# A hybrid decoder block on eight cores: key rows projected before their norm, one angle table, six tiles loaded at once, queries ahead of the conv

### What is the reference?

```python
h = rms_norm(x, g_mix)                       # x: (4, 4096, 1024)
z = h @ w_in                                 # 5192 columns
u_conv, q, k, v, qi, ki, wi, gc, ga = split(z)
q, k, qi, ki = (apply_rope(t, cos, sin) for t in (q, k, qi, ki))
y_conv = conformer_conv(u_conv, ...)         # GLU, 31 taps along the rows, LayerNorm, silu, @ w_conv_out
y_attn = dsa_attention(q, k, v, qi, ki, wi * idx_scale) @ w_attn_out   # top 256 keys by indexer score
x = x + (sigmoid(gc) * y_conv + sigmoid(ga) * y_attn) @ w_o
x = x + hier_moe(rms_norm(x, g_ffn), ...)    # group top 1, expert top 2 of 4
out = rms_norm(x, g_final)
```

### What was edited?

- In the key stage ScalarE still squares each row tile for its sum of squares, but then copies it to bf16 unscaled. GpSimd turns the sum into the scale (mean, then the power -0.5). VectorE applies the scale as it ropes K and the indexer's key together, out of two neighbouring PSUM banks, and ScalarE as it copies V. V has one PSUM bank instead of two; the transposed rows have three buffers instead of two.
- One table of sines and cosines for all 32 blocks is made in stage one, by VectorE between the turned tiles of rounds 0 and 1, and serves both stages. The key rows come in an order in which a core's own block of each pair is first; the causal mask follows it.
- The first six row tiles of stage one have buffers of their own and are loaded without a wait.
- In each round the query units stand ahead of the first two gates and the conv, and the conv's statistics come after gate 6 instead of after gate 3. The last round does four gates ahead of the conv and its statistics after the last gate; the small sign products move there from the key stage.
- The key weights come as one packed array, cast into SBUF during stage one. The first three key tiles are loaded and normed (squared and copied) at the end of stage one. Only the constant columns of V are set. The waits for stage one's stores move to the end of the key stage.

```diff
@@ own_plan
-        plan += [("G", r, 0), ("G", r, 1), ("C", r, 0), ("C", r, 1)]
         if r + 1 < NR:
             plan += [("W", r + 1)] + [("Q", r + 1, s, h) for s in range(2) for h in range(2)]
-            plan += [("G", r, 2), ("G", r, 3), ("ST", r)]
-            plan += [("G", r, g) for g in range(4, 8)]
+            plan += [("G", r, 0), ("G", r, 1), ("C", r, 0), ("C", r, 1)]
+            plan += [("G", r, g) for g in range(2, 7)] + [("ST", r), ("G", r, 7)]
             plan += [("QT", r + 1, 0), ("QT", r + 1, 1)]
         else:
-            plan += [("G", r, g) for g in range(2, 6)] + [("ST", r), ("G", r, 6), ("G", r, 7)]
+            plan += [("G", r, g) for g in range(4)] + [("C", r, 0), ("C", r, 1)]
+            plan += [("G", r, g) for g in range(4, 8)] + [("ST", r)] + [("X", qg) for qg in range(4)]
@@ pool_own
+            for k in range(4):
+                e.dma_start(out=wA[:, 2 * k:2 * k + 2, :].rearrange("p a b -> p (a b)"),
+                            in_=wA_d[:, 2176 * k:2176 * k + 2176]).then_inc(d_wA, 16)
@@ sp_own
-                at_least(e, o_hb, t - 2)
+                at_least(e, o_hb, t - 2 if t >= 6 else 0)
...
+            load(0)
+            load(1)
+            sp_angles(e, ropeF, pos_full, d_posF)
+            load(2)
             e.dma_start(out=gmix[:], in_=gmix_d).then_inc(d_con, 16)
-            sp_angles(e, ropeO, pos_own, d_posO)
+            load(3)
+            load(4)
+            load(5)
...
+                if r == NR - 1:
+                    e.wait_ge(o_hb, 3 * NR)
+                    for i in range(3):
+                        keys_load(e, i)
...
-            for s_ in range(2):
-                e.wait_ge(d_qs[s_], 32 * NR)
-            e.wait_ge(d_mcs, 16 * NR)
-            e.wait_ge(d_sgs, 16 * NR)
@@ act_own
-                if u[0] == "G" and (u[2] == 4 if r + 1 < NR else u[2] == 6):
+                if u[0] == "G" and u[2] == 7:
                     own_wait_read(e, ("ST", r))
                     e.activation(rstd[:], rstd[:], AF.Sqrt, bias=EPS, scale=1.0).then_inc(a_sd, 1)
...
+                    if u[0] == "G":
+                        e.wait_ge(o_rf, OAT["T", NR - 1, 2] + 1)
+                        for i_ in range(3):
+                            keys_norm(e, i_)
@@ dve_own
+                if u == ("T", 1, 0):
+                    dve_angles.n = v.n
+                    dve_angles(e, ropeF, NB, d_posF, 0)
+                    v.n = dve_angles.n
                 if u == ("Q", 0, 0, 0):
-                    dve_angles.n = v.n
-                    dve_angles(e, ropeO, NS, d_posO, 0)
-                    v.n = dve_angles.n
                     e.wait_ge(a_sin, 2)
@@ new
+        def keys_norm(e, i):
+            e.wait_ge(d_xA[i % 3], 16 * (i // 3 + 1))
+            at_least(e, e_tp, i - 3)
+            at_least(e, a_hb, i)
+            e.activation(hb[i % 4][:], xtB[i % 3][:], AF.Square, accum_out=ssK[:, i:i + 1]).then_inc(a_sq, 1)
+            e.wait_ge(a_sq, i + 1)
+            e.activation(hb[i % 4][:], xtB[i % 3][:], AF.Copy).then_inc(a_hb, 1)
@@ pool_keys
-            for kc in range(8):
-                e.dma_start(out=wA[:, kc, 0:1024], in_=w_in_v[:, kc, C_K:C_K + 1024]).then_inc(d_wA, 16)
-                e.dma_start(out=wA[:, kc, 1024:1088], in_=w_in_v[:, kc, C_KI:C_KI + 64]).then_inc(d_wA, 16)
-            e.memset(V[:], 1.0).then_inc(p_mem, 1)
+            e.memset(Vh[:, :, :, 64:66], 1.0).then_inc(p_mem, 1)
+            for i in range(NB):
+                e.wait_ge(a_sq, i + 1)
+                e.tensor_scalar(rsK[:, i:i + 1], ssK[:, i:i + 1], 1.0 / D, EPS, ALU.mult, ALU.add).then_inc(g_rm, 1)
+                e.wait_ge(g_rm, i + 1)
+                e.tensor_tensor(rsK[:, i:i + 1], rsK[:, i:i + 1], mhalf[:], ALU.pow).then_inc(v_rs, 1)
@@ pe_keys
-                for b, c0, n, s in ((bk[2 + p], 0, 512, e_k), (bk[4 + p], 512, 512, e_v), (bk[6], 1024, 64, e_ki)):
+                kp = pair[1 + i % 2]
+                for c0, n in ((0, 512), (512, 64)):
                     for kc in range(8):
-                        i = e.matmul(b[:, 0:n], hTA[p][:, kc, :], wA[:, kc, c0:c0 + n], start=(kc == 0), stop=(kc == 7))
-                    i.then_inc(s, 1)
+                        t = e.matmul(kp[:, c0:c0 + n], hTA[i % 3][:, kc, :], wA[:, kc, c0:c0 + n], start=(kc == 0), stop=(kc == 7))
+                t.then_inc(e_k, 1)
+                at_least(e, a_V, i)
+                for kc in range(8):
+                    t = e.matmul(bk[6][:, 0:512], hTA[i % 3][:, kc, :], wA[:, kc, 576:1088], start=(kc == 0), stop=(kc == 7))
+                t.then_inc(e_v, 1)
+                if i + 2 < NB:
+                    turn(i + 2)
+                if i >= 1:
+                    part2(i - 1)
@@ dve_keys
-                dve_rope(e, bk[2 + p], 8, ropeF, ti, kr[p], tA[p], tB[p], v_kr)
-                e.wait_ge(e_ki, ti + 1)
-                v = Steps(e, v_step)
-                dve_rope(e, bk[6], 1, ropeF, ti, kir[p], tC[p], tD[p], v_step)
+                v.did(e.scalar_tensor_tensor(ta[:].rearrange("p (h d) -> p h d", h=18), kv, rsK[:, i:i + 1],
+                                             ropeF["cos"][:, i, :].unsqueeze(1).to_broadcast([128, 18, 32]), ALU.mult, ALU.mult))
+                e.scalar_tensor_tensor(tb[:].rearrange("p (h d) -> p h d", h=18), kv, rsK[:, i:i + 1],
+                                       ropeF["sin"][:, i, :].unsqueeze(1).to_broadcast([128, 18, 32]), ALU.mult,
+                                       ALU.mult).then_inc(v_kr, 1)
```

More of the change, by code:

```diff
@@ L247, in build_nc @@
         gmix = sb("gmix", [128, 8], F32, MP)
+        ssK = sb("ssK", [128, NB], F32, MP)
+        rsK = sb("rsK", [128, NB], F32, MP)
         ss = two("ss", [128, 1], F32, MP)
@@ L272, in build_nc @@
         A0 = MH.at
[L274 to L282, removed]
+        mU = Mem(TOP - 46144, TOP)
+        wA = sb("wA1", [128, 8, 1088], BF16, mU)
+        cosF = sb("cosF", [128, NB, 32], F32, mU)
+        sinF = sb("sinF", [128, NB, 32], F32, mU)
+        xtB = [sb("xtB%d" % i, [128, D], F32, mU) for i in range(3)]
+        xt_at = mU.at
+        mc_s = sb("mc_s", [128, 2, 8, 128], BF16, mU)
+        sga_s = sb("sga_s", [128, 2, 8, 128], BF16, mU)
+        m2 = Mem(A0, TOP - 46144)
         cs_at = m2.at
@@ L285, in build_nc @@
         csq = sb("csq", [128, 4, 256], F32, m2)
+        G4 = sb("G4", [128, 4, 4, 320], BF16, m2)
         mR = Mem(cs_at, m2.at)
[L287 to L290, removed]
+        tR = {n: sb("own_" + n, [128, NB, 32], t, mR) for n, t in (("ang", F32), ("tmp", F32), ("ki", I32), ("kf", F32))}
+        ropeF = dict(cos=cosF, sin=sinF, pi=sb("posiF", [128, NB], I32, m2), pf=sb("posfF", [128, NB], F32, m2),
+                     iv=sb("ivF", [128, 32], F32, m2), **tR)
         wq = sb("wq", [128, 8, 1032], BF16, m2)
@@ L314, in build_nc @@
         mean = sb("mean", [128, 256], F32, m2)
-        msq = sb("msq", [128, 256], F32, m2)
-        rstd = sb("rstd", [128, 256], F32, m2)
+        msq, rstd = cs1, cs2
         snT = sb("snT", [128, 4, 256], BF16, m2)
         sgc = sb("sgc", [128, 2, 8, 128], F32, m2)
-        mc_s = sb("mc_s", [128, 2, 8, 128], BF16, m2)
-        sga_s = sb("sga_s", [128, 2, 8, 128], BF16, m2)
+        x5 = sgc[:].rearrange("p a b c -> p (a b c)")
+        xtP = [xtB[i][:] for i in range(3)] + [x5[:, 0:1024], x5[:, 1024:2048], nc.alloc_sbuf_tensor_at("s_xt5", [128, D], F32, offset=xt_at)[:]]
         mA = Mem(A0, TOP)
@@ L333, in build_nc @@
         kiT = sb("kiT", [128, S], BF16, mK)
[L334 to L344, removed]
+        m1 = Mem(mK.at, TOP - 46144)
+        hTA = [sb("hTA%d" % i, [128, 8, 128], BF16, m1) for i in range(3)]
+        kr = two("kr", [128, 640], BF16, m1)
+        kA = two("kA", [128, 576], F32, m1)
+        kB = two("kB", [128, 576], F32, m1)
         m3 = Mem(mK.at, TOP)
@@ L420, in build_nc @@
         d_identb = sem("d_identb")
-        d_posO, d_posF = sem("d_pos_own"), sem("d_pos_full")
+        d_posF = sem("d_pos_full")
         d_wq, d_wu_, d_wgate, d_wga, d_wco, d_cv = (sem("d_w_q"), sem("d_w_u"), sem("d_w_conv_gate"), sem("d_w_attn_gate"),
                                                     sem("d_wco"), sem("d_conv"))
-        d_xB = [sem("d_x_own%d" % i) for i in range(3)]
-        d_xA = [sem("d_x_full%d" % i) for i in range(2)]
+        d_xB = [sem("d_x_own%d" % i) for i in range(6)]
+        d_xA = [sem("d_x_full%d" % i) for i in range(3)]
         d_wA = sem("d_w_keys")
@@ L600, in own_wait_read, with xt @@
                 e.wait_ge(o_v, rel_v[u])
+        def xt(t):
+            return xtP[t] if t < 6 else xtB[t % 3][:]
         def own_norm_scale(e, t):
@@ L799, in stat, with signs @@
                 return e.matmul(b[:, 256:512], ones[:], cs2[:], start=True, stop=True)
+            def signs(u, b):
+                h = slice(32 * u[1], 32 * u[1] + 32)
+                if u[1] == 0:
+                    e.wait_ge(v_sgb, 1)
+                    e.wait_ge(d_t32, 16)
```

(197 more changed lines are left out.)

111 lines of the change are left out of this document (24 added, 87 removed).

### Where does the old version spend its time?

The page is one execution under the profiler, slowest core; times in us unless marked ns, Lnnn a source line. Parts: engine busy times, 40 slices in busy tenths (PEclk is TensorE's granted clock), DMA queues, the critical chain, the costliest instruction groups (busy, mean ns, idle before and its releaser), DMA issues.

```text
span 1825.9 us, 37832 instructions; the slowest of 8 cores (1807.2 to 1825.9 us)
## 1 busy us (share of the span) xinstructions
PE 1352.7 (74%) x12025; PEld 811.0 (44%) x12025; DVE 1200.0 (66%) x1894; ACT 982.3 (54%) x1397; POOL 448.6 (25%) x1098
## 2 busy tenths in 40 slices
PE   0577888888328876566777687898885877399988
PEld 0355666666214443122333343455454554154443
DVE  0644445444577776699999999999992565233346
ACT  2343444333226665788888887898774222152123
POOL 2111111100420000443222122222441444330245
PEclk9888999999759999689899998999997998599999
DMA  9722333222453331153323023123333876336643
GB/s 173 137 82 71 93 94 93 65 64 64 96 105 96 95 92 53 25 101 61 59 50 59 13 47 59 16 53 60 63 58 96 289 241 217 102 90 233 236 172 128
DMA packets 94621, 182.59 MB, mean 100 GB/s; under 512 B 22304, under 2 KB 51104, under 8 KB 94432
## 3 DMA queue, kind: packets, MB, share of 16 engines
q1 hardware_dynamic: 70864, 112.36, 19.8%
q0 software_dynamic: 23568, 67.81, 17.6%
HBM read 174.11 MB, written 62.46 MB: 130 GB/s over the span
## 4 chain that ended last, share of the span: by engine, by line
PE 34%; DVE 25%; issue 20%; ACT 7%; DMA 6%; SPq 5%; POOL 2%; DVEq 1%; ACTq 0%; POOLq 0%
DVE s_jnk L1325 9%; PE banks L1897 7%; SPq L694 4%; PE banks L1929 4%; PE banks L1073 4%; PE banks L774 3%; PE banks L786 3%; DVE s_jnk L1316 2%; PE banks L754 2%; DMA s_xtB<-x_own 2%; ACT s_Ab L1275 2%; PE banks L1563 2%; ACT s_Eb L1285 2%; PE banks L737 1%; DMA s_sgab<-sga_d 1%
## 5 line engine op out<-in xcount | busy, mean ns | idle before, releaser
L1325 DVE TENSOR_SCALAR_CACHE_REDUCE s_jnk<-s_sc,s_stt 128x1024 uint8<-128x1024 f32 (+11 forms) x195 | 499.2, 2609 | 33.9 <-POOL s_stt L1413 26.2
L1285 ACT ACTIVATE s_Eb<-banks 128x1024 bf16<-128x1024 f32 x272 | 279.3, 1041 | 108.4 <-PE banks L1231 104.4
L1275 ACT ACTIVATE s_Ab<-banks 128x1024 bf16<-128x1024 f32 (+1 forms) x288 | 280.4, 1012 | 3.4 <-PE banks L1205 3.4
L1228 PE MATMUL banks<-s_ident,s_msk 128*128 128x512 bf16 x544 | 174.5, 404 | 87.7 <-DVE s_msk L1335 80.8
L1231 PE MATMUL banks<-s_qTb,s_KT 128*128 128x256 bf16 x1088 | 174.4, 286 | 0.0
L1073 PE MATMUL banks<-s_wA,s_hTA 128*128 128x512 bf16 (+1 forms) x768 | 125.2, 320 | 34.0 <-DVE s_kir L1143 34.0
L1231 PEld LDWEIGHTS banks<-s_qTb,s_KT 128*128 128x128 bf16 x1088 | 111.4, 102 | 83.1 <-issue 17.0
L1410 POOL TENSOR_SCALAR s_stt<-s_stt,s_Q2tab 128x1 f32<-128x1 f32 x195 | 64.5, 331 | 340.4 <-DVE s_jnk L1325 336.7
L1245 PE MATMUL banks<-s_V,s_Eb 128*128 128x66 bf16 x2176 | 116.2, 196 | 43.1 <-ACT s_Eb L1285 39.8
L1897 PE MATMUL banks<-s_wgu,s_h2T 128*128 x608 | 142.4, 382 | 1.0 <-issue 0.9
L1245 PEld LDWEIGHTS banks<-s_V,s_Eb 128*128 128x128 bf16 x2176 | 94.4, 99 | 102.7 <-issue 94.2
(11 more groups left out here) (290 smaller groups left out, 2539.3 us busy)
## 6 DMA issues: line engine op xcount, KB each, us to landing
s_xtA<-x_full SPq DMA_DIRECT2D x32, 512.0 KB, 3.9
wgub_d<-w_gu POOLq DMA_DIRECT2D x32, 512.0 KB, 10.6
s_wgu<-wgub_d SPq DMA_DIRECT2D x32, 512.0 KB
s_xtB<-x_own SPq DMA_DIRECT2D x16, 512.0 KB, 6.7
wdb_d<-w_down POOLq DMA_DIRECT2D x16, 512.0 KB, 11.7
s_xob<-x_own SPq DMA_DIRECT2D x16, 512.0 KB, 6.3
x_d<-s_x1r SPq DMA_DIRECT2D x16, 512.0 KB
s_wd<-wdb_d SPq DMA_DIRECT2D x16, 512.0 KB
```

The costliest lines, as they stand in the source:

```text
L1228: e.matmul(bk[b + hg][:, 0:512].rearrange("p (a b) -> p a b", a=4), msk[p][:, kb * 128:(kb + 1) * 128], ident[:].unsqueeze(1).to_broadcast ...
L1275: e.activation(Ab[k % 6][:, :, 0:W], two_[:, :, 0:W], AF.Relu).then_inc(a_ring, 1)
L1285: e.activation(Eb[k % 3][:], pair[b // 2][:].rearrange("p (a b) -> p a b", a=8), AF.Exp, scale=ATT_SCALE).then_inc(a_ring, 1)
L1325: e.tensor_scalar(jnk[p][:, 0:L], sc[m % 3][:, 0:L], stt[p][:, 2:3], 0.0, ALU.is_ge, ALU.add, accum_out=stt[p][:, 3:4]).then_inc(v_c[p], 1)
```

### How fast was the old version?

| | before |
|---|---|
| median of 3 runs | 1822.43 us (1821.65 to 1833.94) |
| the profiled execution | 1827.48 us; span of its slowest core 1825.9 us |
| busy share of the span | PE 74%, DVE 66%, ACT 54%, POOL 25% |
| chain that ended last | PE 34%, DVE 25%, issue 20%, ACT 7%, DMA 6%, SyncE's queue 5% |
| mean DMA rate | 100 GB/s |
| granted TensorE clock, mean of the span | 0.896 |

### What was predicted before the run?

The prediction placed the gain in the first 720 us, where TensorE waits or idles, the handover being largest: 54 + 42 + 18 + 27 - 7 = 134 us off, giving 1688 us, range 1662 to 1722.

### Did it help?

The edit saved 7.5% of the run time.

The changed kernel took 1686.37 us (median of 4 runs, 1685.78 to 1688.92), the kernel before 1822.04 us in the same comparison. The ratio is 0.9249, with a 95% interval of 0.9213 to 0.9284: faster by 7.5%. In some executions the cores of one die run slower at a lower clock; comparisons leave those out.

A forecast was written before the change was run, and what follows sets the result against it.

The forecast's parts named there:

- The handover: Last gated conv tile to first key projections: angles and key loads move earlier, about 5 us remain, 54 us off.
- The key stage: Key tiles: fewer VectorE steps, deeper buffers and no normalising round trip recover most of TensorE's 35 us idle, 27 us off.
- The rounds: Stage one: queries and gates ahead fill the conv-input wait, 42 us off; delayed sigmoids and longer last tail, 7 us back.
- The start: Start-up: six early loads let the angles overlap, table about 25 us, rope near 50 us, 18 us off.
- The other side: Packed stages granted clock 0.59, not 1.00: keys 250 us, rounds 135 more, about 1950 us; slower by over 1%, chance 0.01.

### Why was the prediction right in its total and off in three terms?

The main cause of the result is that 55 of the 141 us between the two slowest spans were a handover in which TensorE had nothing to do, and 74 more came off two stages in which TensorE waited once in every key tile and once in every round (41.4 and 32.7 us). The forecast was 1688 us, in a range of 1662 to 1722, and the time was 1686.4. That its sum of 134 us came so near is partly luck, since its misses cancel: the key stage gave 14 us more than its term, the rounds and the start 6 and 5 us less.

**The handover, 54 us forecast, 54.9 measured.** The forecast took the stretch from the last gated tile to the first key projection and left 5 us; 3 remained. Runs split it. A second angle table put at the head of the key stage made the handover 23.6 us longer. In the kernel before, with only the memset of V cut to its constant columns, the time fell from about 1824 to 1807.3 us, since one VectorE instruction of the table had been held while the memset ran. The remaining 15 us are, by the trace of the kernel before, 7.4 us of the last store and the load of the positions ahead of the table and about 10 us of the first tiles' norms behind it, less the 3 us that are left; no run takes these apart.

**The key stage, 27 us forecast, 41.4 measured: the mis-sized term.** The forecast took TensorE's idle share, 9.5 of 50 us or 35 us over the stage, and let most of it come back. But the 40.5 busy us of that window hold a little more than TensorE's own work: they make 4.56 us a tile, and the packed stage runs at 4.41. All of the idle time came back, and more: 1.23 us a tile, 39 us over 32 tiles. It also named the causes loosely, as fewer VectorE steps, deeper buffers and no norm round trip together. In the kernel before, every tile's projections waited for the previous tile's rope, and the trace shows that loop as 5.64 us long. One at a time in the changed kernel (whose period is 4.41 us), the projections waiting for the previous rope gave 5.34 us and 30 us more on the mean core, the unfused rope 4.76 us and 11 us, the scale ahead of the turn about 4.75 us and 11 us, of which 3 fall ahead of the stage. So the main cure was to take the rope out of the loop. K had two banks already; the indexer's key had one, and now has a second beside K's. The unscaled rows, which lead the change's description, are a small part. But the twelve rope instructions were 3.36 us of the loop in the kernel before, so their number mattered there too. With the loop put back into the changed kernel the period was 5.34 us, not 5.64, and no run takes those 0.30 us apart, nor tries the unscaled rows in the kernel before.

**The rounds, 42 less 7 us forecast, 32.7 less 3.3 measured.** The forecast let all of the wait for the shifted conv input go, since more work now stands ahead of each conv. With only the former order put back, the kernel took 35 us more, so the mechanism was right. That wait gave 38 us (50.5 to 12.4) and not 42: the first round still waits 7.6 us and the last 3.5. Inside the rounds the clock was missed: a conv matmul took 417 ns behind a 5 us wait and 273 without it, 13 us over the eight rounds that the forecast did not count. Against it stands a 13 us wait for ScalarE to read the next round's GLU products, which the forecast named and gave too little. In both kernels ScalarE does this behind a silu and a table load; with the later statistics the silu starts 6.7 us after the first GLU product (205.36 to 212.09) instead of 4.3 (329.76 to 334.08). Between the two marks TensorE's waits fell from 55 to 30 us and its busy time from 318 to 310. Two gates of the last round, 3.5 us of products, also moved from behind the last conv to ahead of it, so on equal work the rounds gave 36 us and the tail cost 7. In that tail the forecast was right about the cause: the normalised rows are ready at 422.6 us, ScalarE is busy with key norms until 426.3, and the silu follows, for which TensorE waits 13.7 us instead of 7.5:

```profile
421.33 1.23 DVE L956 TENSOR_TENSOR s_csb<-s_csb,s_cs 128x1024 f32<-128x1024 f32 x1
...
425.28 1.06 ACT L1008 ACTIVATE s_hb<-s_xtB 128x1024 bf16<-128x1024 f32 x1
426.35 1.28 ACT L871 ACT_TABLE_LOAD   x1
427.65 2.07 ACT L871 ACTIVATE s_snT<-s_csb,s_lnb,s_lng 128x256 bf16<-128x256 f32 x4
```

**The start, 18 us forecast, 13.2 measured.** The forecast let the table of sines and cosines overlap the early loads. It had the rope start near 50 us behind a table of 25 us, which means a table begun near 25. The table began at 29.6 and took 23.5 us; the rope ran at 56.7. ScalarE squares tile 3 before it scales tile 2, and tile 3 landed at 25.7:

```profile
17.09 1.06 ACT L792 ACTIVATE s_hb<-s_xtB 64x1024 bf16<-64x1024 f32 x1 [6.77 <-DMA s_xtB<-x_halo]
...
25.82 1.06 ACT L792 ACTIVATE s_hb<-s_sgc 128x1024 bf16<-128x1024 f32 x1 [6.54 <-DMA s_sgc<-x_own]
...
26.87 1.13 ACT L797 ACTIVATE s_hb<-s_xtB,s_rs 64x1024 bf16<-64x1024 f32 x1
```

Tile 2, the last that the table's place in the order waits for, was there at 17.1 and scaled at 26.9. No run took the early loads away by themselves, so this term rests on the traces.

**The other side.** The forecast's way to a slower kernel was a granted clock of 0.59 in the packed stages. The clock did not fall there: it was 1.00 in the key stage, as before, and 0.97 to 1.00 in the rounds, where the kernel before had 0.90 to 0.93. The forecast's figure for that way, about 1950 us, is also too high by its own terms: 1688 plus 95 us (250 for the keys instead of 182 less 27) and 135 us is about 1920. The stages behind the keys gave 2 us.

### What carries over to other kernels?

A stretch between two stages in which TensorE does nothing is the first place to look, and its work (tables, weights, first loads) often fits beside an earlier stage; measure the gap from the last result of one stage to the first product of the next. In a pipelined loop, look for the instruction that the bottleneck waits for in every pass and ask which buffer makes it wait: here a second bank for the indexer's key, with the wait that it took away, was worth 30 us, and eight instructions 11. When a wait of TensorE is filled, count its clock too: here the work behind the wait took 6 us, and 3.7 without the wait.

### What did the runs show of the hardware?

A 14.2 us memset on GpSimd held one VectorE instruction until it ended, on all eight cores: a cast on four of them (16.9 us instead of 0.69), a `tensor_scalar` on the others (14.7 to 15.3 us instead of 0.69). All of these read one tile in SBUF and write another. The Trainium skill, page "SBUF — State Buffer", section "Who interferes with whom", names cast and `tensor_scalar` among the instructions that can take the port pair which VectorE shares with GpSimd, exclusively and for a whole instruction; the trace agrees. It also says that whoever issues first gets the pair. The trace does not bear that out simply: the cast's record begins 2.1 us ahead of the memset's on all four of its cores, the `tensor_scalar`'s 0.5 us ahead on two and 0.1 us behind on two, and all eight end 0.5 to 0.6 us after the memset. The times of GpSimd's instructions in a trace are rough, and no run here settles it.
